# Gate and up products split by halves of the bank, down products of the last two turns behind their own gate and up, and rows read back by pairs of choices

## What was changed

In every turn the gate and up products of an item are formed one after the other, each into half of the bank, with semaphores of their own for the arrival of gate and up weights, and a signal when the gate products are done, at which SyncE issues the next gate load. In the last two turns (four items) an item's transposes and down products follow its own gate and up. The rows are read back by pairs of choices, pair 6 and 7 first, then 4 and 5, 2 and 3, 0 and 1. VectorE starts adding behind its last copy and takes choices 6, 7 and 3 of all tiles and 4 and 5 of tiles 2 and 3. TensorE takes 4 and 5 of tiles 0 and 1, 2 of all tiles, the residual of tiles 2 and 3, and 0 and 1 of all tiles. VectorE adds the residual of tiles 0 and 1 itself.

```diff
+PE_TILES, DVE_TILES = (0, 1), (2, 3)
+PE_RESIDUAL = (2, 3)
+COUNT3 = 2 * NT + 2 * len(DVE_TILES)
...
+        PAIRS = [[pair_of(E, 6 + t) for t in range(NT)],
+                 [pair_of(E, 4), pair_of(E, 5), pair_of(AF, 0), pair_of(AF, 1)],
+                 [pair_of(E, t) for t in range(NT)],
+                 [pair_of(AF, 0), pair_of(AF, 1), pair_of(PF[:, D:3 * D], 0), pair_of(PF[:, 4 * D:6 * D], 0)]]
...
# SyncE
+            def last_loads(s, items, e):
+                for b, (_, parts) in enumerate(items):
+                    ours = [(w, e[w]) for w in sorted({w for _, w in parts})]
+                    sp.wait_ge(gate_done, s + (b + 1))
+                    for w, no in ours:
+                        gate_weights(sp, w, no)
+                    gate_up_done(s + b)
+                    for w, no in ours:
+                        up_weights(sp, w, no)
+                    rows_done(s + b)
+                    for w, no in ours:
+                        down_weights(sp, w, no)
...
                     if ours:
+                        sp.wait_ge(gate_done, s + (b + 1))
+                    for w, no in ours:
+                        gate_weights(sp, w, no)
+                    if ours:
                         gate_up_done(s + b)
                     for w, no in ours:
-                        gate_up_weights(sp, w, no)
+                        up_weights(sp, w, no)
...
-            for b in (-1, 0, 1):
+            for b in (-2, -1, 0):
                 written(b)
-            early_rows(0)
+            read_back(3, 0)
+            read_back(3, 1)
+            sp.wait_ge(xt_dve, first + 3)
+            read_back(3, 2)
+            gate_up_done(first + 2)
+            read_back(3, 3)
+            written(1)
             rows_done(first + 2)
-            for t in range(1, NT):
-                early_rows(t)
-            for b in (2, 3):
-                written(b)
             for t in range(NT):
-                for h in range(2):
-                    k = slice(2 * h, 2 * h + 2)
-                    sp.dma_start(LATE_ROWS[t][:, k, :], rows[t][:, k, :]).then_inc(late_in[t][h], 16)
+                read_back(2, t)
+            written(2)
+            for t in range(NT):
+                if t >= 2:
+                    sp.wait_ge(added, 2 * t - 2)
+                read_back(1, t)
+            written(3)
+            for t in range(NT):
+                read_back(0, t)
...
# VectorE
+            for b in range(N_FINAL):
+                if b + 1 < N_FINAL:
+                    xg_transpose(s + (b + 1), last_ring(b + 1), last_uses(n_short, b + 1) + 1)
+                hidden(s + (b + NT), b, lag(b))
+                y_copy(s, b, last_ring(b), last_uses(n_short, b))
             for t in range(NT):
+                add_pair(3, t)
+            for t in DVE_TILES:
+                add_pair(2, t)
+            for t in range(NT):
+                dve.wait_ge(pair_in[1][t], 16)
+                add_choice(3, t, COUNT3 + t + 1)
             dve.wait_ge(ln3_in, 32)
...
+                    if t not in PE_RESIDUAL:
+                        h = slice(i * 512, (i + 1) * 512)
+                        step.tell(dve.tensor_tensor(X[:, t, h], X[:, t, h], pair[i], ALU.add), added, COUNT3 + NT + 2 * t + i + 1)
+                        pair[i] = X[:, t, h]
...
# TensorE
-                    for half in range(2):
-                        for c in range(4 * half, 4 * half + 4):
+                    for g, (arrived, done) in enumerate(((gate_in, gate_done), (up_in, gu_done))):
+                        for w in slots(b):
+                            k = turn(items[b][0])
+                            pe.wait_ge(arrived[buffer(k, w)], fill(k, w) * 16)
+                        for c in range(NC):
                             for r, w in parts[b]:
-                                last = nc.tensor.matmul(banks[b % 2][r, :], XGT[at(b)][:, c, r], SLOTS[w][0][:, :, c, :],
-                                                        start=(c == 0), stop=(c == NC - 1))
-                        if b and half == 0:
+                                last = nc.tensor.matmul(banks[b % 2][r, g * F_EXP:(g + 1) * F_EXP], XGT[at(b)][:, c, r],
+                                                        SLOTS[w][0][:, g, c, :], start=(c == 0), stop=(c == NC - 1))
+                        last.then_inc(done, 1)
+                        if b and g == 0 and overlap:
                             h_transpose(s + (b + NT - 1), b - 1)
-                    last.then_inc(gu_done, 1)
-                    if b:
+                    if not overlap:
+                        h_transpose(s + (b + NT), b)
+                        rows_free(b)
+                        rows_half(0, b, parts[b])
+                        rows_half(1, b, parts[b]).then_inc(down_done, 1)
+                    elif b:
...
+            for t in PE_TILES:
+                pe.wait_ge(pair_in[2][t], 16)
+                add_choice(t, 4)
+                add_choice(t, 5)
             for t in range(NT):
+                pe.wait_ge(pair_in[1][t], 16)
+                add_choice(t, 2)
+            for t in range(NT):
+                if t in PE_RESIDUAL:
+                    pe.wait_ge(added, COUNT3 + t + 1)
                     for i in range(2):
+                        nc.tensor.matmul(banks[2 * t + i][:, :], ident[:, :], X[:, t, i * 512:(i + 1) * 512],
+                                         start=False, stop=False)
+                pe.wait_ge(pair_in[0][t], 16)
+                add_choice(t, 0)
+                add_choice(t, 1)
```

More of the change, by code:

```diff
@@ L71 @@
 SLOT = 3 * NC * F_EXP
-LATE = 4
 PE_CHOICES = 6
+PE_TILES, DVE_TILES = (0, 1), (2, 3)
+PE_RESIDUAL = (2, 3)
+COUNT3 = 2 * NT + 2 * len(DVE_TILES)
 def whole(slot):
@@ L261, in build @@
         AF = AT[:, :, :].rearrange("p c n -> p (c n)")
[L262 to L265, removed]
+        pair_of = lambda flat, i: flat[:, i * 2 * D:(i + 1) * 2 * D].rearrange("p (k d) -> p k d", k=2)
+        PAIRS = [[pair_of(E, 6 + t) for t in range(NT)],
+                 [pair_of(E, 4), pair_of(E, 5), pair_of(AF, 0), pair_of(AF, 1)],
+                 [pair_of(E, t) for t in range(NT)],
+                 [pair_of(AF, 0), pair_of(AF, 1), pair_of(PF[:, D:3 * D], 0), pair_of(PF[:, 4 * D:6 * D], 0)]]
         LN3 = W[:, SEL0:SEL0 + 2 * D].rearrange("p (g d) -> p g d", g=2)
@@ L291, in build @@
         wq_in, wo2_in, sh_in, rw_in = sem("wq_in"), sem("wo2_in"), sem("shared_in"), sem("router_in")
-        gate_up_in = [sem(f"gate_up_in{b}") for b in range(SLOTS_N + 1)]
+        gate_in = [sem(f"gate_in{b}") for b in range(SLOTS_N + 1)]
+        up_in = [sem(f"up_in{b}") for b in range(SLOTS_N + 1)]
         down_in = [sem(f"down_in{b}") for b in range(SLOTS_N + 1)]
@@ L315, in build @@
         kp_rotated = sem("k_pe_rotated")
+        gate_done = sem("gate_products_done")
         gu_done, silu_done, h_ready, ht_done, ht_copied, down_done = (
@@ L328, in build @@
         idx_ready, to_ready = sem("idx_ready"), sem("to_ready")
-        early_in = [[sem(f"early_choices_in{t}_{h}") for h in range(2)] for t in range(NT)]
-        late_in = [[sem(f"late_choices_in{t}_{h}") for h in range(2)] for t in range(NT)]
+        pair_in = [[sem(f"choices{2 * q}_{2 * q + 1}_in{t}") for t in range(NT)] for q in range(TOP_K // 2)]
         diag_ready, summed = sem("diagonal_ready"), sem("choices_summed")
@@ L495, in build, with gate_weights, up_weights @@
         block = ctx.enter_context(nc.Block())
+        def gate_weights(eng, b, e):
+            eng.dma_start(SLOTS[b][0][:, 0, :, :], exp_w_gate[0, e, :, :].rearrange("e (p c) n -> (e p) c n", c=NC)
+                          ).then_inc(gate_in[b], 16)
+        def up_weights(eng, b, e):
+            eng.dma_start(SLOTS[b][0][:, 1, :, :], exp_w_up[0, e, :, :].rearrange("e (p c) n -> (e p) c n", c=NC)
+                          ).then_inc(up_in[b], 16)
         def gate_up_weights(eng, b, e):
-            for g, w in enumerate((exp_w_gate, exp_w_up)):
-                eng.dma_start(SLOTS[b][0][:, g, :, :], w[0, e, :, :].rearrange("e (p c) n -> (e p) c n", c=NC)
-                              ).then_inc(gate_up_in[b], 16)
+            gate_weights(eng, b, e)
+            up_weights(eng, b, e)
         def down_weights(eng, b, e):
@@ L617, in _ @@
             first = last_start(n_before) + N_LAST
-            stretch(first, FINAL_ITEMS[0:2], lambda i: FINAL_ROW + 1)
+            last_loads(first, FINAL_ITEMS[0:2], [expert(FINAL_ROW + 1, w) for w in range(4)])
             rows = y_rows.rearrange("(k t p) d -> t p k d", k=TOP_K, t=NT)
@@ L624, in written, with read_back @@
                 sp.wait_ge(y_free[last_ring(b)], (last_uses(n_before, N_LAST + b) + 1) * 16)
-            def early_rows(t):
-                for h in range(2):
-                    k = slice(LATE + 2 * h, LATE + 2 * h + 2)
-                    sp.dma_start(EARLY_ROWS[t][:, 2 * h:2 * h + 2, :], rows[t][:, k, :]).then_inc(early_in[t][h], 16)
-            for b in (-1, 0, 1):
```

(93 more changed lines are left out.)

## What the kernel has to compute

```python
def moe_ffn(x, router_w, router_bias, w_gate, w_up, w_down, sh_gate, sh_up, sh_down):
    ...                                   # top_idx: 8 experts per token; gates: their weights
    out = jnp.dot(jax.nn.silu(t @ sh_gate) * (t @ sh_up), sh_down)
    for e in range(N_EXPERTS):            # 64 experts, width 256
        h = jax.nn.silu(t @ w_gate[e]) * (t @ w_up[e])
        out = out + gates[:, e:e + 1] * (h @ w_down[e])
    return out.reshape(B, S, D)
# in reference():
    h = layer_norm(DEEPNORM_ALPHA * h + ffn, ln3_g[l], ln3_b[l])
```

## Baseline

| what | value |
|---|---|
| time, median of 3 runs | 1143.06 us (1142.19 to 1146.64) |
| the profiled execution: its own time, its span | 1144.42 us, 1142.3 us |
| mean granted TensorE clock | 0.963 of full speed |
| busy share: PE, DVE, POOL, ACT | 92%, 38%, 25%, 15% |
| DMA in slices of the routed experts | 400 to 414 GB/s in most of them |
| last eight slices of the span (28.6 us each), GB/s | 409 413 402 400 333 306 412 133 |
| 980 to 1020 us | PE busy 34.56 of 40 us, clock 1.00, DMA share 1.00, 404 GB/s |
| 1020 to 1060 us | PE busy 30.66 of 40 us, clock 0.79, DMA share 0.88, 356 GB/s |
| 1081 to 1100 us | PE busy 16.20 of 19 us, clock 0.91, DMA share 1.02, 408 GB/s |
| 1100 to 1129 us | PE busy 27.66 of 29 us, clock 1.00, DMA share 0.73, 289 GB/s |

### Its profile

One profiled execution on the slowest core, in us unless ns is written; L12 is line 12 of the kernel. 1 busy time (PEld: TensorE's weight loads), 2 busy tenths in 40 slices (PEclk: granted clock), 3 DMA queues, 4 the chain that ended last, 5 costly groups with the idle time before them and its releaser, 6 DMA issues.

```text
span 1142.3 us, 11146 instructions
## 1 busy us (share of the span) xinstructions
PE 1055.5 (92%) x3679; PEld 504.5 (44%) x3679; DVE 430.9 (38%) x984; ACT 169.5 (15%) x418; POOL 284.4 (25%) x351
## 2 busy tenths in 40 slices
PE   8999998989897888979999999899989999976987
PEld 3444745464646465433434443344334343322333
DVE  0222437546444436854433242223232222221144
ACT  0010113223322112001111131011111110110100
POOL 1001000000000000064454453534453355440100
PEclk9999997989998989989999999899999999988999
DMA  9500036000004405049899999999999999998793
GB/s 387 207 1 0 1 148 230 0 1 1 1 1 183 168 15 221 40 159 369 325 408 412 413 408 413 414 407 370 410 412 401 365 409 413 402 400 333 306 412 133
DMA packets 58051, 288.47 MB, mean 253 GB/s; under 512 B 14132, under 2 KB 14188, under 8 KB 32656
## 3 DMA queue, kind: packets, MB, share of 16 engines
q1 hardware_dynamic: 38720, 250.89, 54.5%
q0 software_dynamic: 17040, 35.71, 8.3%
q10 hardware_dynamic: 2240, 1.22, 0.4%
HBM read 275.68 MB, written 29.88 MB: 267 GB/s over the span
## 4 chain that ended last, share of the span: by engine, by line
PE 77%; DMA 10%; DVE 8%; issue 2%; ACT 1%; POOL 1%; SPq 0%; ACTq 0%; DVEq 0%; POOLq 0%
PE bank L1852 27%; PE bank L1511 19%; PE bank L1819 12%; DMA expert_slots<-in_exp_w_up 8%; PE bank L1687 5%; PE bank L1516 4%; PE bank L1537 3%; PE bank L1882 2%; PE bank L1641 2%; PE bank L1757 1%; DMA expert_slots<-y_rows 1%; PE bank L1625 1%; DVE ln_stats L1161 1%; DMA y_rows<-weights,choice_col 1%; POOL rsqrt_io L695 1%
## 5 line engine op out<-in xcount | busy, mean ns | idle before, releaser
L1852 PE MATMUL bank<-expert_slots,proj 128*64 128x512 f32 (+1 forms) x1056 | 355.2, 628 | 28.4 <-DMA expert_slots<-in_exp_w_up 17.8
L1852 PEld LDWEIGHTS bank<-expert_slots,proj 128*64 128x64 f32 (+1 forms) x1056 | 128.5, 166 | 220.4 <-issue 217.0
L1819 PE MATMUL bank<-expert_slots,proj 128*64 128x512 f32 (+1 forms) x528 | 171.7, 598 | 1.4 <-ACT proj L828 1.4
L754 POOL DMA_INDIRECT proj<-h_rows,mem_k_v x156 | 157.0, 1007 | 48.9 <-issue 41.0
L695 POOL TENSOR_TENSOR rsqrt_io<-rsqrt_io,minus_half 128x1 f32<-128x1 f32 (+2 forms) x20 | 17.2, 860 | 465.7 <-DVE rsqrt_io L1165 193.5
L1222 DVE TENSOR_TENSOR proj<-proj,bank 128x256 f32<-128x256 f32 x53 | 22.3, 421 | 269.0 <-ACT proj L902 269.0
L1511 PE MATMUL bank<-expert_slots,act_transposed 128*128 128x512 f32 (+2 forms) x280 | 116.2, 571 | 0.0
L1819 PEld LDWEIGHTS bank<-expert_slots,proj 128*64 128x64 f32 (+1 forms) x528 | 61.9, 159 | 102.8 <-issue 102.7
L1422 DVE STREAM_TRANSPOSE proj<-proj 128x1024 f32<-128x1024 f32 x49 | 99.2, 2024 | 3.4 <-DMA proj<-h_rows,mem_k_v 2.2
L828 ACT ACTIVATE proj<-bank 128x256 f32<-128x256 f32 (+4 forms) x109 | 44.6, 410 | 332.8 <-PE bank L1516 260.1
L1429 DVE COPY weights<-bank 128x512 f32<-128x512 f32 x49 | 33.9, 692 | 135.0 <-PE bank L1819 135.0
(11 more groups left out here) (271 smaller groups left out, 896.7 us busy)
## 6 DMA issues: line engine op xcount, KB each, us to landing
expert_slots<-in_exp_w_gate SPq DMA_DIRECT2D x63, 1024.0 KB, 12.0
expert_slots<-in_exp_w_up SPq DMA_DIRECT2D x63, 1024.0 KB, 20.4
expert_slots<-in_exp_w_down SPq DMA_DIRECT2D x63, 1024.0 KB, 22.7
expert_slots<-y_rows SPq DMA_DIRECT2D x12, 1024.0 KB, 15.2
expert_slots<-in_w_in SPq DMA_DIRECT2D x8, 992.0 KB, 12.2
weights<-in_w_o SPq DMA_DIRECT2D x1, 4096.0 KB, 13.3
proj<-h_rows,mem_k_v POOLq DMA_INDIRECT x156, 7.9
residual<-in_x SPq DMA_DIRECT2D x4, 512.0 KB, 20.1
```

The costliest lines, as they stand in the source:

```text
L754: pool.indirect_dma_start(out=XG[p][:, g * 256:(g + 1) * 256], out_offset=None, in_=h2_rows.rearrange("t (q d) -> (t q) d", q=4), in_offse ...
L1819: last = nc.tensor.matmul(y_banks(b)[i][r, :], HT[b % 2][:, c, r], SLOTS[w][1][:, c, i * 512:(i + 1) * 512], start=(c == 0), stop=(c == 1))
L1852: last = nc.tensor.matmul(banks[b % 2][r, :], XGT[at(b)][:, c, r], SLOTS[w][0][:, :, c, :], start=(c == 0), stop=(c == NC - 1))
```

## Expected

It took TensorE and weight loads as nearly full in the routed experts, then a full DMA and TensorE alone behind the last scatter. With 9 us from the tail and the rest even, it forecast 1134 us, range 1122 to 1147 us.

## Timing with the edit

New time over old: 0.9925, so faster.

The changed kernel took 1135.38 us (median of 4 runs, 1133.75 to 1136.24) beside 1143.36 us for the kernel before (4 runs, 1142.19 to 1146.64): a ratio of 0.9925, 95% interval 0.9904 to 0.9947, some 8 us or 0.75% faster. The profiled execution took 1136.04 us, its span is 1133.9 us, and its mean granted clock 0.960 (0.963 before).

A forecast was written before the change was run, and what follows sets the result against it.

The forecast's parts named there:

- TensorE alone set the end: End of the kernel before: TensorE forms diagonal and identity products without a gap from 1101 to 1135.95 us, 8.6 us a tile.
- its saved products: Tail: the tiles need 36 products on TensorE instead of 56, saving 20 of 0.86 us, 17 us.
- VectorE's 21 us: Tail: about 4.5 us of layer norm a tile, 1.4 us more for each tile whose residual VectorE adds, 21 us in all.
- 9 us won in the tail: Tail: VectorE sets the pace from near 1109 us, ends near 1130 us, stores near 1133 us: 9 us won.
- the order of the last two turns is even: Last two turns: latencies laid open, mostly inside waits for weights, and a moved down-matrix wait were together counted as even.
- latencies of hidden rows and transposes: Last two turns: four latencies laid open, about 2.5 us each, mostly inside waits for weights.
- a wait for a down matrix that moves to the front: Last two turns: a down matrix queued behind the next item's gate and up is waited for earlier; no size given.
- the full DMA behind the last scatter: Tail: rows come back over a full DMA, 16 MB, about 40 us at 408 GB/s.
- 2 us of cost: Routed items: doubling the records by 256-column products costs a whole item 0.2 us; 2 us allowed over all items.
- 3 us of gain: Routed items: taking up weights later wins perhaps 3 us once, because the DMA itself stays full.
- The slower side: Halves items pay each weight load, 1 us an item; clock falls, tail gives 5 us: 1157 us; slower by over 0.5%: 0.14.

## Looking back

### Why the prediction was right

The main cause of the measured outcome is the tail, and in it the new division of the adds between TensorE and VectorE; the split of gate and up is the second, smaller part. Before, TensorE formed diagonal and identity products for 34.6 us behind the first late rows, 8.6 us a tile, and then came 6.3 us of layer norm and store. After, the first tile's last rows land at 1107.5 us, TensorE needs 2.9 us for the first tile, and VectorE 21.0 us for all four. The new tail without the rest of the change took 1137.2 us beside 1144.4 us, the split alone 1139.4 us, and with the adds divided as before the changed kernel took 1143.9 us.

- **That TensorE alone set the end, and that its saved products would hand the end to VectorE.** Right. The prediction's instants were: last store landed at 1091 us, first sum at 1109, VectorE done at 1130, stores done at 1133. Measured: 1092.9, 1110.4, 1131.5, 1133.9. VectorE's 21 us were 21.0. With four of its adds, 2.9 us of work, left out, the end came 2.4 us earlier.
- **9 us won in the tail.** Somewhat too much. The new tail alone won 7.2 us in whole time and 8.1 us in the profile from the first routed product on. In the changed kernel 9.3 us went between VectorE's last copy of a result and the end, but the last two turns before that copy were 3.4 us longer, so the last four items and the tail together gave 5.9 us.
- **That the order of the last two turns is even.** Right in the sum, by another road than the one told. The prediction set latencies of hidden rows and transposes that are laid open, and a wait for a down matrix that moves to the front, against waits for weights that they fill. That wait came, 8.15 us. The stretch from the first product of the last four items to the last copy did get 3.4 us longer (63.4 against 60.0 us). With the old order put back it was 58.8 us, and still the time to the end stayed at 115.9 us against 115.8. The cost vanishes because the rows are read back through a full queue: choices 0 and 1 of the first tile landed 89.4 to 90.0 us behind the first of the last four items in four kernels whose last copies differed by 4.6 us. With the old order that read was issued 4.3 us earlier and took 18.9 us in place of 14.5. The prediction named the full DMA behind the last scatter, but tied the arrival of the rows to the last store. That it hangs on the bytes queued before instead fits these numbers, and is argued, not shown, for the stretch as a whole.
- **Split products: 2 us of cost against 3 us of gain, even.** A term was missing. With the split alone the kernel took 1139.4 us beside 1144.4 us; 4.2 us of its profile lie behind the first routed product. Up to the first product of the last four items its waits for matrices, those that the profile puts down to nothing included, fell from 16.2 to 13.2 us, which is the 3 us of the prediction, and some 2.2 us went to the shorter records, the twice as many matmuls of 256 columns (an estimate, what is left of the difference), which is its 2 us. It missed that products behind a long wait run slow: half of an item's gate and up took 5.35 to 5.97 us behind waits of 2.5 to 4.3 us and 3.67 us behind waits of 0.3 to 1.6 us. With fewer long waits these slow products cost 1.7 us in place of 5.7, 4.0 us won. It is no strict rule: behind one wait of 2.22 us products ran slow, behind one of 2.36 us they did not. TensorE had waited 4.29 us before its product at 738.64 us in the kernel before, and its granted clock in 720 to 760 us was 0.91, a part of the stretch at the lower of its two levels (1.2 GHz); in the changed kernel it had not waited there, and the clock was 1.00, 2.4 GHz all through.
- **Why 1134 us was still met.** In part by luck. The sum had 9 us from the tail and nothing from the rest. The profile has 5.9 us from the last turns and the tail and 5.1 us from the turns before them, which is 11.0 us, and 2.6 us were lost in the stage of attention, in code that is the same in both. There, in 180 to 240 us, the granted clock was 0.78, against 0.84 before. Other kernels with the same code there began the routed items at 505.7 to 508.4 us. Whether the change shifts this stage or the execution does, no run here settles. So a tail priced too high, a split priced too low and a loss that nobody foresaw nearly cancelled.
- **The slower side, that each narrow weight load would have to be paid.** It did not come. In an item of two experts with 64 tokens each, the two loads of 64 columns fit behind products of 256 columns: 32 records took 3.67 us, against 3.65 us for 16 of 512 columns.

On the weight loads, the Trainium skill ("TensorE: Matmul & The Clock Gate", section "LDWEIGHTS (loading the stationary operand)") gives a load time that grows with the columns of the weights alone; by its formula 128 columns take about 107 ns, an estimate. The trace has 190 ns for a load of 128 columns and 141 ns for one of 64, so it is longer than the formula says, and the measurement decides. It is still below the 0.226 us of a 256-column record, and 16 records of full width took 3.62 us against 3.60 us for 8 of 512 columns.

On the full DMA, the Trainium skill ("DMA: Bandwidth & Descriptors", section "Where 436 GB/s comes from") says that loads from HBM are held to about 358 GB/s by the HBM side, and its section "Measured" has 425 GB/s with the neighbouring core idle. The trace, with one core at work, has 400 to 414 GB/s, so it stands with the second.

### What to carry to other kernels

When an engine is relieved at the end of a kernel, write down the next bound as a timetable: when the last bytes land, what the first tile needs behind them, and what the next engine needs for all tiles. Before making the last producer finish sooner, check whether its consumers wait for it or for a queue of bytes that stands ahead of it; three orders of the last products and loads here had the first tile's last rows back within 0.6 us of each other. And where loads and products are balanced, give each load its own wait and its own release: the gain here was more than the wait itself (3.0 us of waits, 4.0 us of slow products behind them), because most products behind a long wait ran slow.

### What the runs showed that was not expected

- The arrival of the last rows did not depend on when VectorE made its last copy of a result: 89.4, 89.4, 89.5 and 90.0 us behind the first of the last four items, for last copies at 63.4, 58.8, 63.3 and 60.3 us.
- The same unchanged code ahead of the first routed product took 505.7 to 508.4 us in eight kernels; its granted clock in 180 to 240 us was 0.84 in the three that ended it at 505.7 to 505.9 us, and 0.74 to 0.78 in the others, one of which also ended it at 505.9 us. So the clock goes with it, but does not settle it.
- Most of what the new order of the last turns laid open was not the four latencies that the prediction priced at 2.5 us each, of which TensorE's waits show 1.1 to 1.5 us each, but the wait for a down matrix, which it named without a price: 8.15 us for one matrix that took 28.8 us to land behind four loads issued just before it.
